# SiLU of the experts' gate as one ScalarE operation instead of a sigmoid and a VectorE product

## What was changed

In both forms of expert ScalarE computes SiLU from PSUM and writes it to ESIG. VectorE's product of the sigmoid with the gate, and the semaphore between the two, are gone. ESIG is read by the product with the up part, so ScalarE now waits for that product of the step before (eh_done) before it writes ESIG; before, VectorE's own order saw to that. The semaphore egs_done, which tells that the gate is out of its PSUM bank, is now signalled by ScalarE. The sigmoid in the dense layer is as it was.

```diff
                 def sigmoid(u, step, o):
                     act.wait_ge(used, u + (o + 1))
-                    nc.scalar.activation(ESIG[:, :], PS[:, 0], ACT.Sigmoid).then_inc(esig_done, 1)
+                    if not (isinstance(step, int) and step == 0):
+                        act.wait_ge(eh_done, step)
+                    nc.scalar.activation(ESIG[:, :], PS[:, 0], ACT.Silu).then_inc(egs_done, 1)
...
-                def sigmoid_folded(p):
+                def silu_folded(p):
                     act.wait_ge(foldg_done, sb + p + 1)
-                    nc.scalar.activation(ESIG[:, :], PS[:, 5], ACT.Sigmoid).then_inc(esig_done, 1)
+                    act.wait_ge(eh_done, st + p)
+                    nc.scalar.activation(ESIG[:, :], PS[:, 5], ACT.Silu).then_inc(egs_done, 1)
...
-                def gated_e(step):
-                    dve.wait_ge(esig_done, step + 1)
-                    nc.vector.tensor_tensor(ESIG[:, :], PS[:, 0], ESIG[:, :], ALU.mult).then_inc(egs_done, 1)
...
-                    gated_e(st + p)
...
-                def gated_small(p):
-                    dve.wait_ge(esig_done, st + p + 1)
-                    nc.vector.tensor_tensor(ESIG[:, :], PS[:, 5], ESIG[:, :], ALU.mult).then_inc(egs_done, 1)
...
-                    gated_small(p - 1)
```

More of the change, by code:

```diff
@@ L230, in hybrid_encoder @@
         gat_done, xeh_done, xel_done = sem("gat_done"), sem("xeh_done"), sem("xel_done")
-        esig_done, egs_done, eh_done = sem("esig_done"), sem("egs_done"), sem("eh_done")
+        egs_done, eh_done = sem("egs_done"), sem("eh_done")
         et_done, eth_done, etl_done = sem("et_done"), sem("eth_done"), sem("etl_done")
@@ L847, in step @@
                     up_copy(up + 4 if isinstance(p, int) and p == 1 else up + 2, p - 1)
-                    sigmoid_folded(p - 1)
+                    silu_folded(p - 1)
                     for o in (5, 6, 7, 8):
@@ L866, in small_expert @@
                 up_copy(ub + EXP_U - 4, STEPS - 1)
-                sigmoid_folded(STEPS - 1)
+                silu_folded(STEPS - 1)
                 hi_expert(ub, te, EARLY_U + 1)
@@ L1332, in expert @@
                     lo_expert(ub, 6)
-                    gated_e(st)
                 else:
-                    gated_e(st)
                     lo_expert(ub, 5)
@@ L1341, in expert @@
                 hidden_lo_e(st)
-                gated_e(st + 1)
                 lo_expert(ub, 9)
@@ L1416, in small_expert @@
                 lo_expert(ub, EARLY_U + 1)
-                gated_small(STEPS - 1)
                 hidden_small(STEPS - 1)
```

## The computation

```python
def _swiglu(h, w_gate, w_up, w_down):
    return (jax.nn.silu(h @ w_gate) * (h @ w_up)) @ w_down

def _moe_swiglu(h, router_w, router_b, w_gate, w_up, w_down):
    ...
    for e in range(N_EXPERTS):
        y = y + combine[:, e:e + 1] * _swiglu(t, w_gate[e], w_up[e], w_down[e])
```

## The kernel as it stood

| what | value |
|---|---|
| time, median of 3 (lowest to highest) | 1469.19 us (1467.9 to 1473.52) |
| the profiled execution, its time and its span | 1471.04 us, 1469.2 us |
| busy share of the span: TensorE, VectorE, ScalarE | 94%, 79%, 64% |
| weight copies HI<-RAW in the experts (L731) | 328, 1.915 us each; 59.1 us of idle time before them, 55.0 of it until a DMA |
| remainders in the experts (L1275) | 163 + 165, 2.284 us each |
| expert weight transfers | 334 of 1 MB, median 8.2 us from issue to landing |
| DMA rate, mean and highest of 40 slices | 307 and 425 GB/s |
| chain that ended last: TensorE, VectorE | 69%, 19% |

### Its profile

How to read it: one execution, slowest core, us unless ns; L and a number is a source line. 1 busy time by engine, 2 the same in 40 slices (tenths; PEclk the granted TensorE clock), 3 DMA queues, 4 the chain that set the end, 5 groups by cost and what they waited for, 6 DMA issues and landing times.

```text
span 1469.2 us, 17524 instructions
## 1 busy us (share of the span) xinstructions
PE 1383.4 (94%) x6244; PEld 1113.8 (76%) x6244; DVE 1161.0 (79%) x931; ACT 935.3 (64%) x755; POOL 52.2 (4%) x45
## 2 busy tenths in 40 slices
PE   7999989999999799988999998989998899999997
PEld 6888867888877688866778876768886668888885
DVE  5454557555466789879999988999988999988996
ACT  5433453434335556778877768887767877777772
POOL 0000001000000000000010000001001002000000
PEclk9999999999999899999999999999999999999999
DMA  9654415555542669889999999999999999999992
GB/s 371 263 183 172 143 64 204 200 174 184 187 168 115 252 258 374 340 311 412 422 375 409 407 330 387 423 385 394 421 369 336 420 422 358 422 387 345 422 385 94
DMA packets 65944, 451.36 MB, mean 307 GB/s; under 512 B 7716, under 2 KB 7860, under 8 KB 13536
## 3 DMA queue, kind: packets, MB, share of 16 engines
q1 hardware_dynamic: 60912, 434.20, 75.3%
q0 software_dynamic: 4976, 16.40, 3.9%
HBM read 442.79 MB, written 8.91 MB: 307 GB/s over the span
## 4 chain that ended last, share of the span: by engine, by line
PE 69%; DVE 19%; issue 8%; ACT 3%; DMA 1%; SPq 0%; DVEq 0%; ACTq 0%
PE PS L1455 21%; PE PS L1457 21%; PE PS L1456 21%; DVE LOD L1275 6%; DVE LOE L1275 5%; ACT HI L731 1%; PE PS L1463 1%; PE PS L1783 1%; DVE EH L1389 1%; DVE ESIG L1384 1%; DVE LOD L913 1%; DMA RAW<-in_w 1%; DVE X L1007 1%; DVE SM L994 1%; DVE X L1011 1%
## 5 line engine op out<-in xcount | busy, mean ns | idle before, releaser
L731 ACT ACTIVATE HI<-RAW 128x2048 fp32r<-128x2048 f32 x328 | 613.5, 1915 | 59.1 <-DMA RAW<-in_we 55.0
L1275 DVE TENSOR_TENSOR LOD<-RAW,HI 128x2048 fp32r<-128x2048 f32 x163 | 368.7, 2284 | 31.3 <-ACT HI L731 31.0
L1275 DVE TENSOR_TENSOR LOE<-RAW,HI 128x2048 fp32r<-128x2048 f32 x165 | 371.3, 2284 | 20.6 <-ACT HI L731 20.5
L913 DVE TENSOR_TENSOR LOD<-RAW,HI 128x2048 fp32r<-128x2048 f32 x71 | 162.6, 2291 | 161.2 <-ACT HI L536 161.1
L536 ACT ACTIVATE HI<-RAW 128x2048 fp32r<-128x2048 f32 x71 | 135.9, 1914 | 194.8 <-PE PS L1457 187.0
L1455 PE MATMUL PS<-HI,XEH 128*128 128x512 f32 x560 | 221.5, 396 | 3.0 <-DVE LOE L1275 2.9
L1457 PE MATMUL PS<-HI,XEL 128*128 128x512 f32 x560 | 218.5, 390 | 0.0
L1844 PE MATMUL PS<-HI,XEH 128*128 128x512 f32 x336 | 142.9, 425 | 14.0 <-DVE LOE L1275 7.7
L1455 PE MATMUL PS<-HI,XTH 128*128 128x512 f32 (+1 forms) x384 | 148.4, 386 | 3.9 <-DVE XTL L924 3.9
L1457 PE MATMUL PS<-HI,XTL 128*128 128x512 f32 (+1 forms) x384 | 146.9, 382 | 0.0
L1456 PE MATMUL PS<-LOD,XTH 128*128 128x512 f32 (+1 forms) x384 | 146.8, 382 | 0.0
(11 more groups left out here) (252 smaller groups left out, 2007.2 us busy)
## 6 DMA issues: line engine op xcount, KB each, us to landing
RAW<-in_we SPq DMA_DIRECT2D x334, 1024.0 KB, 8.2
RAW<-in_w SPq DMA_DIRECT2D x71, 1024.0 KB, 4.8
EARLY<-in_we SPq DMA_DIRECT2D x2, 1024.0 KB, 8.2
RAW<-in_w SPq DMA_DIRECT2D x3, 512.0 KB, 7.4
acc_rows<-X POOLq DMA_DIRECT2D x3, 512.0 KB, 4.3
MTF<-in_memt SPq DMA_DIRECT2D x4, 256.0 KB, 6.1
XTF<-in_xt SPq DMA_DIRECT2D x1, 1024.0 KB, 14.8
X<-in_x SPq DMA_DIRECT2D x1, 1024.0 KB, 20.2
```

Source lines behind the costliest of these rows:

```text
L731: nc.scalar.activation(HI[:, split_slot(o)], RAW[:, s], ACT.Copy).then_inc(hi_done, 1)
L913: nc.vector.tensor_tensor(LOD[:, u % RD], RAW[:, u % R], HI[:, u % RD].bitcast(f32), ALU.subtract).then_inc(lo_done, 1)
L1275: nc.vector.tensor_tensor(lo_slot(split_slot(o)), RAW[:, s], HI[:, split_slot(o)].bitcast(f32), ALU.subtract).then_inc(lo_done, 1)
```

## Timing with the edit

The edit hardly moved the run time (-0.35%).

The changed kernel takes 1463.56 us, median of 11 runs (1461.95 to 1467.0), against 1469.19 us of the kernel before in the same number of runs. The ratio is 0.9965, 95% interval 0.9957 to 0.9974: 5.6 us, or 0.35%, faster.

What follows compares the result with a forecast made beforehand. The prediction took VectorE to bound the small experts and TensorE the large ones, with weight transfers stopping the gain. From 1469.2 us it took off 21 x 0.39 = 8.2 us, giving 1461.0 us, range 1454 to 1470.

Steps and rivals of the forecast that it cites:

- the likeliest case by its chances: Whole kernel: faster by over 0.5%, chance 0.50, against 0.45 for within 0.5% and 0.05 for slower by over 0.5%.
- The products of the large experts bring nothing: Large experts: TensorE sets the pace, so removing 35 products from VectorE, which has slack there, gains nothing.
- SiLU costs ScalarE what the sigmoid did, its table stays loaded, and the new wait for the hidden product costs nothing: ScalarE, all experts: SiLU takes 0.594 us, one table load of 1.3 us serves all, and the added wait ended long before.
- The rival in which every SiLU brings two table loads and 1484 us: ScalarE, small experts: table reloads add 2.6 us per step, 15 us slower in all; slower by over 0.5% had chance 0.05.
- At most 21 x 0.68 = 14.3 us: Small experts: 21 products of 0.68 us lie on the chain of waits, so removing them gains 14.3 us at most.
- The transfers stop the gain: Small experts: a 14.06 us step would ask 447 GB/s, more than any slice moved, so weight transfers limit the gain.
- They stop it near 14.35 us a step, for 21 x 0.39 = 8.2 us: Small experts: transfers hold steps near 14.35 us, down from 14.74, gaining 0.39 us in each of 21, 8.2 us.

## Afterwards

### Why the prediction was right about the place and the sign, and too high in the gain

The prediction was 1461.0 us, range 1454 to 1470, and the kernel took 1463.56: inside the range, but where it forecast a gain of 8.2 us the gain was 5.6 us, and the likeliest case by its chances (faster by over 0.5%, 0.50) was not what came (0.35% faster).

**The main cause.** The gain is made in the three small experts alone, where VectorE set the pace, and it ends when the weight transfers take the pace over. With VectorE's product with the gate out of the small experts only, the kernel took 1463.58 us against 1469.41, ratio 0.9965, the ratio of the full change; with it out of the large experts only, 1469.49 us, ratio 1.0. A step of a small expert fell from 14.74 to 14.14 us until the lead of the ring of six weight blocks (the blocks that are loaded ahead of their use) was used up, after two to four steps, and then rose to 14.9 us, at 422 GB/s. With transfers 6.25% smaller in the small experts, in as many packets, the changed kernel kept 14.14 us in all full steps and took 1459.19 us (4 executions), 10.2 us below the kernel before; the same smaller transfers without the change brought nothing (ratio 0.9998). So the transfers took some 4 to 5 us of a possible 9 to 10.

Point by point:

- *The products of the large experts bring nothing, as TensorE sets the pace there.* Right: ratio 1.0 with only those removed; TensorE is busy for 99.95 of 100 us in a large expert after the change.
- *SiLU costs ScalarE what the sigmoid did, its table stays loaded, and the new wait for the hidden product costs nothing.* Right: 594 ns against 594 ns, one table load of 1283 ns for all 56, and 1.6 us of idle time before the 21 SiLUs of the small experts, against 1.4 us before the sigmoids, put down to TensorE and not to the hidden product. The rival in which every SiLU brings two table loads and 1484 us did not come about. The Trainium skill says in "ScalarE: Activation LUTs", "Step-by-step: what each stage is for", that ScalarE's throughput is the same for every function and that only the cost of a table-set switch differs; by that rule SiLU and sigmoid are equal, and the trace agrees.
- *At most 21 x 0.68 = 14.3 us, the time of the product in every step of the small experts, lie on the path.* A little high. The step fell by 14.74 - 14.14 = 0.60 us: VectorE starts its next instruction before the product's 0.68 us are over (it follows 0.60 us behind in the timeline). The bound is 21 x 0.60 = 12.6 us. Even with the smaller transfers not all of it came: the last interval of a small expert fell by 0.14 us only (10.52 to 10.38), as VectorE waits 0.56 us for TensorE there.
- *The transfers stop the gain.* Right, and shown by the smaller transfers, with which the late steps fell from 14.9 to 14.14 us.
- *They stop it near 14.35 us a step, for 21 x 0.39 = 8.2 us.* This term was mis-sized. There is no even step. The average gain was 5.6 / 21 = 0.27 us, made of steps that gained 0.60 and of steps that lost 0.15 or so. No row gave the 14.35 us: the 6.29 MB of a step in that time is 438 GB/s, above the 425 GB/s that the prediction itself named as the most of any slice (the page has 423), and by that figure a step needs 14.8 us, longer than the 14.74 it had. The reading that failed was that 427 GB/s, six blocks of 1.05 MB in 14.74 us, was a rate that the transfers could hold, with some room above it. It was already more than they deliver: in the kernel before, 422 to 423 GB/s arrived in single steps, and the time to landing grew from 8.0 to 9.1 us during one small expert. What they hold is 422 GB/s, 6.29 MB in 14.9 us. The lead with which the ring came into the small expert hid this. That the time fell inside the range owes something to luck: 14.35 us was the pace of no row, and only the average over two kinds of steps came near it.

The Trainium skill's "DMA: Bandwidth & Descriptors", section "Bandwidth", gives 425 GB/s for a single transfer of 16 MB, issued from GpSimd, on a core that streams alone. The trace, with transfers of 1 MB issued from SyncE, 422 GB/s in the late steps, agrees within 1%.

### What to carry to other kernels

When an engine that sets the pace gets lighter, set the time of a step against bytes divided by a rate that the transfers have been seen to hold, and not against the rate that the step already reads: a ring filled in an earlier stage can lend the difference for a few steps. Look at the time from issue to landing step by step; where it grows, the transfers are already behind, and the stage has only its lead left to win. Here it grew when 427 GB/s were asked for, and stayed level at 400 and at 417. Here less work for VectorE and fewer bytes were worth 5.6 and 0 us alone and 10.2 us together.

### What the runs showed that was not expected

- A step can be slower after work is removed. The late steps were 14.9 us, against 14.74 before, because the quicker early steps had spent the ring's lead. At this pace a slot goes round in 14.85 us: 10.36 us to landing, a copy of 1.92, a remainder of 2.30, and 0.27 in the gaps between them.
- A byte less can be worth more than its share of time to landing: with 6.25% fewer bytes the landing fell from 10.3 to 7.5 us, 27%, since blocks were no longer asked for faster than they arrive.
- How long the lead lasts differs from expert to expert and from execution to execution: two steps in expert 1 and four in expert 5 of the changed kernel, one to two in the run with only the small experts changed. What sets the lead at an expert's start was not tried.
